# Norm ahead of the input projection: x turned by the host, and a row of norm factors spread by one product, instead of transposes on the chip

### What does this kernel compute?

```python
def rms_norm(x, g):
    y = xf * lax.rsqrt(jnp.mean(xf * xf, axis=-1, keepdims=True) + EPS)
    return y * g

h = rms_norm(x, attn_norm_g[l])
proj = h @ w_in[l]                    # 1024 x 2824
# ... conv, gated delta rule (4 heads), window attention (8 q heads) on proj
x = x + jnp.concatenate([y_a, y_b], axis=-1) @ w_out[l]
x = x + hier_moe(rms_norm(x, ffn_norm_g[l]), ...)   # 16 experts, top 2 in the top group
```

### What was edited?

The host adds an input x_turned, in which each tile's x has the channels in the partitions (eight blocks of 128 channels by 128 tokens); a new tile xT takes it by a transfer of 512 KB per tile. On VectorE scale_x multiplies xT by the gain, computes the factors as before, and multiplies the unit matrix by them into a diagonal (rstd_diag, in a free half of X); x itself is not scaled. On TensorE one product of ones with the diagonal puts the row of 128 factors into all partitions of bank 0, and copy_hT multiplies xT by that row. This product stands in level 5 behind projection piece 5, the transposes stood behind v0. The first projection piece's weights are loaded in two halves with a semaphore of their own. Two masks change place for room: key_mask shares lg_sums, and upper_strict is made late in the projection's room. Two waits on own semaphores become steps of a counter.

```diff
         def _(sp):
             sp.dma_start(xt[:, :], x[0, 0:P, :]).then_inc(L.x_loaded, 16)
+            sp.dma_start(xT[:, :, :], x_turned[0]).then_inc(L.xT_loaded, 16)
+
             def load_w(c):
                 c0, n = CHUNKS[c]
+                if c == 0:
+                    n //= 2
+                    sp.dma_start(w_sb[:, :, 0:n], w_in[0, :, 0:n].rearrange("(k p) n -> p k n", p=P)).then_inc(half_w_loaded, 16)
+                    c0 = n
...
             def load_x(t):
                 if later(t):
-                    sp.wait_ge(F.h_turned, t)
+                    sp.wait_ge(F.ssx_ready, t)
                     sp.dma_start(xt[:, :], x[0, bass.ts(t, P), :]).then_inc(L.x_loaded, 16)
+                    sp.wait_ge(F.hT_ready, 2 * t)
+                    sp.dma_start(xT[:, :, :], x_turned[t]).then_inc(L.xT_loaded, 16)
...
-            def turn_h(t):
-                pe.wait_ge(F.h_scaled, t + 1)
-                if not isinstance(t, int) or t:
-                    pe.wait_ge(F.chunk_copied, 6 * t)
-                for k in range(KD):
-                    ins = turn(pm[k // 4][:, (k % 4) * P:(k % 4 + 1) * P], xt[:, k * P:(k + 1) * P])
-                ins.then_inc(F.h_turned, 1)
+            def spread_rstd(t):
+
+                pe.wait_ge(F.rstd_ready, t + 1)
+                if later(t):
+                    pe.wait_ge(F.chunk_copied, 6 * t - 1)
+                mm(pm[0][:, 0:P], ones[:, :], rstd_diag).then_inc(F.rstd_spread, 1)
...
             def start(t):
-                turn_h(t)
+                spread_rstd(t)
                 project(t, 0)
...
                         ahead(5)
+                        if nn is not None:
+                            spread_rstd(nn)
...
                 ins.then_inc(B.v0_done, 1)
-                if nn is not None:
-                    turn_h(nn)
...
                 def scale_x(self):
-                    v.wait_ge(F.ssx_ready, self.t + 1)
-                    rsqrt(self.scale_step, fs[:, 1:2], fs[:, 2:3], fs[:, 3:4], fs[:, 0:1], 1.0 / D)
-                    v.tensor_scalar(xt[:, :], xt[:, :], fs[:, 1:2], None, ALU.mult).then_inc(F.h_scaled, 1)
...
-                def copy_hT(self):
-                    v.wait_ge(F.h_turned, self.t + 1)
+                    v.wait_ge(L.xT_loaded, 16 * self.t + 16)
                     if not later(self.t):
                         v.wait_ge(L.gain1_loaded, 16)
+                    self.scale_step(v.tensor_tensor(xT[:, :, :], xT[:, :, :], wide(gain1[:, :]), ALU.mult))
+                    v.wait_ge(F.ssx_ready, self.t + 1)
...
+                    rsqrt(self.scale_step, fs[:, 1:2], fs[:, 2:3], fs[:, 3:4], fs[:, 0:1], 1.0 / D)
+                    v.tensor_scalar(rstd_diag, ident[:, :].rearrange("p (a n) -> p a n", a=2), fs[:, 1:2], None,
+                                    ALU.mult).then_inc(F.rstd_ready, 1)
...
+                def copy_hT(self):
+                    v.wait_ge(F.rstd_spread, self.t + 1)
                     for b in range(2):
-                        v.tensor_tensor(hT[:, 4 * b:4 * b + 4, :], heads(pm[b]), wide(gain1[:, 4 * b:4 * b + 4]),
-                                        ALU.mult).then_inc(F.hT_ready, 1)
+                        v.tensor_tensor(hT[:, 4 * b:4 * b + 4, :], xT[:, 4 * b:4 * b + 4, :],
+                                        pm[0][:, 0:P].unsqueeze(1).broadcast_to([P, 4, P]), ALU.mult).then_inc(F.hT_ready, 1)
...
-    by_row = {}
+    by_row = {"x_turned": np.asarray(inputs["x"])[0].reshape(NT, P, KD, P).transpose(0, 3, 2, 1)}
```

More of the change, by code:

```diff
@@ L62, with build @@
 NSMALL = 11
-VF, VS, VB, VL = 17, 12, 39, 12
+VF, VS, VB, VL = 17, 13, 40, 12
 BIG = 1e30
-def build(nc, x, attn_norm_g, w_in, conv_w, a_log, dt_bias, out_norm_g, q_norm_g, k_norm_g, sinks,
+def build(nc, x, x_turned, attn_norm_g, w_in, conv_w, a_log, dt_bias, out_norm_g, q_norm_g, k_norm_g, sinks,
           w_out, ffn_norm_g, b_group, b_expert, w_router, w_gate_up, w_down, out, dbg=None):
@@ L86, in build @@
         upper = sb("upper", [P])
-        upper_strict = sb("upper_strict", [P])
         level_mask = sb("level_mask", [len(LEVELS), CH])
@@ L101, in build @@
         pick_sums, lg_sums = sb("pick_sums", [NL]), sb("lg_sums", [P])
-        key_mask = sb("key_mask", [P])
+        key_mask = lg_sums
         xt = sb("xt", [D])
         hT = sb("hT", [KD, P])
+        xT = sb("xT", [KD, P])
         pqkv = sb("pqkv", [3 * HP])
@@ L127, in build @@
         Y = sb("Y", [H, P])
+        rstd_diag = X[:, 0:2, CH:P]
         Xd, Yd, a10T = X[:, :, 0:CH], Y[:, :, 0:CH], Y[0:CH, :, CH:P]
@@ L164, in build @@
         iota_f, row_f = part(P), part(TOPK, NT)
+        upper_strict = part(P)
         over = part(NE, RANKS - 2)
@@ L230, in wide @@
             return ap4.unsqueeze(2).broadcast_to([P, ap4.shape[1], n])
-        L = sems("gain1_loaded consts_loaded masks_made weights_ready dve_consts x_loaded xr_loaded mid_stored masked")
+        L = sems("gain1_loaded consts_loaded masks_made weights_ready dve_consts x_loaded xT_loaded xr_loaded mid_stored masked")
+        half_w_loaded = ctx.enter_context(nc.semaphore("half_w_loaded"))
         w_loaded = [ctx.enter_context(nc.semaphore(f"w_loaded{c}")) for c in range(NC_)]
         wo_loaded = ctx.enter_context(nc.semaphore("wo_loaded"))
-        F = sems("ssx_ready h_scaled h_turned hT_ready chunk_done chunk_copied halo_ready conv_step"
+        F = sems("ssx_ready rstd_ready rstd_spread hT_ready chunk_done chunk_copied halo_ready conv_step"
                  " tap_ready conv_done tanh_ready qkvT_ready swa_squared swa_gained qkn_ready u_ready"
@@ L243, in build @@
                  " y_copied z_done zt_done x_updated xT_updated ks_done r_ready v0_done v_ready o2_done kd_ready s_done s_updated"
-                 " o_ready ya_ready swa_turned qT_ready kWin_ready kOld_ready vOld_ready vWin_ready scores_done"
-                 " top_found sc_ready p_ready p_turned pT_ready pv_done sums_done g_ready sink_exp yb_ready y_turned yT_ready out_done"
+                 " o_ready ya_ready swa_turned qT_ready kWin_ready kOld_ready vWin_ready scores_done"
+                 " sc_ready p_ready p_turned pT_ready pv_done sums_done g_ready sink_exp yb_ready y_turned yT_ready out_done"
                  " xm_ready ss2_ready hm_ready hm_turned hT2_ready quarters_done quarters_ready logits_done lg_ready back_step late_step")
@@ L415, in project @@
                         pe.wait_ge(F.hT_ready, 2 * t + 2)
+                        if c and later(t):
+                            pe.wait_ge(F.chunk_copied, 6 * t)
                     else:
@@ L418, in project @@
                     if isinstance(t, int) and t == 0:
-                        pe.wait_ge(w_loaded[c], 16)
+                        pe.wait_ge(w_loaded[c] if c else half_w_loaded, 16)
                 if c < 3:
                     for h in range(H):
+                        if c == t == 0 and h == H // 2:
+                            pe.wait_ge(w_loaded[c], 16)
                         for k in ks:
@@ L478, in rank_ahead @@
                 pe.wait_ge(A.picks, 1)
-                mm(pm[1][:, 0:n], upper_strict[:, :], picks[:, 0:n], True, False)
+                mm(pm[1][:, 0:n], upper_strict, picks[:, 0:n], True, False)
                 mm(pm[1][:, 0:n], ones[:, :], cums[:, 0:n], False, True).then_inc(A.ranked, 1)
@@ L720, in _ @@
             pe.wait_ge(A.rank_ready, 1)
-            mm(pm[1][:, 0:n], upper_strict[:, :], picks[:, AHEAD * NE:], True, False)
+            mm(pm[1][:, 0:n], upper_strict, picks[:, AHEAD * NE:], True, False)
             for t in range(AHEAD, NT - 1):
@@ L1278, in scale_x @@
                 def scale_x(self):
+                    v.wait_ge(L.xT_loaded, 16 * self.t + 16)
+                    if not later(self.t):
+                        v.wait_ge(L.gain1_loaded, 16)
+                    self.scale_step(v.tensor_tensor(xT[:, :, :], xT[:, :, :], wide(gain1[:, :]), ALU.mult))
                     v.wait_ge(F.ssx_ready, self.t + 1)
+                    if not later(self.t):
+                        v.wait_ge(L.masks_made, 1)
                     rsqrt(self.scale_step, fs[:, 1:2], fs[:, 2:3], fs[:, 3:4], fs[:, 0:1], 1.0 / D)
-                    v.tensor_scalar(xt[:, :], xt[:, :], fs[:, 1:2], None, ALU.mult).then_inc(F.h_scaled, 1)
+                    v.tensor_scalar(rstd_diag, ident[:, :].rearrange("p (a n) -> p a n", a=2), fs[:, 1:2], None,
+                                    ALU.mult).then_inc(F.rstd_ready, 1)
                     assert self.scale_count[0] == VS, self.scale_count
                 def copy_hT(self):
-                    v.wait_ge(F.h_turned, self.t + 1)
-                    if not later(self.t):
-                        v.wait_ge(L.gain1_loaded, 16)
+                    v.wait_ge(F.rstd_spread, self.t + 1)
                     for b in range(2):
-                        v.tensor_tensor(hT[:, 4 * b:4 * b + 4, :], heads(pm[b]), wide(gain1[:, 4 * b:4 * b + 4]),
```

(15 more changed lines are left out.)

### Where does the old version spend its time?

How to read it: one execution, slowest core, us unless ns; L and a number is a source line. 1 busy time by engine, 2 the same in 40 slices (tenths; PEclk the granted TensorE clock), 3 DMA queues, 4 the chain that set the end, 5 groups by cost and what they waited for, 6 DMA issues and landing times.

```text
span 1029.0 us, 19086 instructions
## 1 busy us (share of the span) xinstructions
PE 949.5 (92%) x7597; PEld 701.5 (68%) x7597; DVE 591.2 (57%) x1804; ACT 234.8 (23%) x606; POOL 208.5 (20%) x302
## 2 busy tenths in 40 slices
PE   5989999999999999999999987886898999897994
PEld 5687777787687687697696664745666657566571
DVE  2356865774784775775776676885242324343343
ACT  1233233233332331331431340310010001010110
POOL 7010010010010010010010012002434335455542
PEclk9999999999999999999999996895998999899998
DMA  8900101101001001001000072124458658678321
GB/s 310 357 21 2 42 1 42 42 1 43 22 21 42 22 22 42 21 21 42 2 22 25 19 285 104 64 68 164 162 191 310 220 202 289 228 256 319 104 72 44
DMA packets 49299, 109.79 MB, mean 107 GB/s; under 512 B 11047, under 2 KB 12327, under 8 KB 49200
## 3 DMA queue, kind: packets, MB, share of 16 engines
q1 hardware_dynamic: 32880, 82.87, 22.6%
q0 software_dynamic: 14592, 25.22, 7.3%
q10 hardware_dynamic: 1728, 0.31, 0.2%
HBM read 108.35 MB, written 25.17 MB: 130 GB/s over the span
## 4 chain that ended last, share of the span: by engine, by line
PE 87%; DVE 8%; issue 3%; DMA 1%; ACT 1%; POOLq 0%; POOL 0%; ACTq 0%; DVEq 0%
PE pm L394 79%; PE pm L397 7%; DVE X L1472 1%; PE pm L752 1%; DMA qkvT<-h_mid,w_sb 0%; DVE w_sb L1163 0%; DMA xt<-in_x 0%; DVE pqkv L1331 0%; DVE hT L1289 0%; DVE bs L1529 0%; DVE bs L1155 0%; DVE bs L1154 0%; DVE bs L1153 0%; DVE pT L1391 0%; DVE pqkv L1714 0%
## 5 line engine op out<-in xcount | busy, mean ns | idle before, releaser
L394 PEld LDWEIGHTS pm<-hT,w_sb 128*128 128x128 f32 x1544 | 176.2, 194 | 6.3 <-DVE hT L1289 3.4
L394 PE MATMUL pm<-hT,w_sb 128*128 128x128 f32 x1544 | 177.2, 277 | 2.8 <-DVE hT L1289 2.8
L394 PE MATMUL pm<-w_sb,hT 128*128 128x512 f32 (+1 forms) x384 | 145.2, 529 | 0.0
L394 PE MATMUL pm<-wo_sb,pT 128*128 128x512 f32 x256 | 117.3, 606 | 2.1 <-ACT pT L991 1.4
L394 PEld LDWEIGHTS pm<-w_sb,hT 128*128 128x128 f32 x384 | 70.6, 190 | 55.8 <-issue 51.2
L394 PE MATMUL pm<-ctmp,w_sb 128*128 128x128 f32 x768 | 96.8, 285 | 9.5 <-issue 7.7
L1814 POOL TENSOR_TENSOR tail<-tail,rows 128x512 f32<-128x512 f32 x8 | 10.2, 1273 | 453.8 <-ACT aTm L945 453.8
L394 PEld LDWEIGHTS pm<-ctmp,w_sb 128*128 128x128 f32 x768 | 92.1, 199 | 12.9 <-issue 12.3
L1331 DVE SCALAR_TENSOR_TENSOR pqkv<-ci,cw,pqkv 128x128 f32<-128x128 f32 x288 | 77.7, 345 | 18.4 <-ACT pqkv L926 17.9
L394 PEld LDWEIGHTS pm<-wo_sb,pT 128*128 128x128 f32 x256 | 47.6, 194 | 53.6 <-issue 50.4
L1678 DVE TENSOR_TENSOR ci<-pm,gain 128x512 f32<-128x512 f32 x32 | 20.6, 686 | 107.5 <-PE pm L752 68.0
(11 more groups left out here) (307 smaller groups left out, 1520.3 us busy)
## 6 DMA issues: line engine op xcount, KB each, us to landing
w_sb<-in_w_gate_up SPq DMA_DIRECT2D x12, 2048.0 KB
w_sb<-in_w_down SPq DMA_DIRECT2D x12, 1024.0 KB
w_sb<-in_w_in SPq DMA_DIRECT2D x5, 2048.0 KB, 17.6
wo_sb<-in_w_gate_up SPq DMA_DIRECT2D x4, 2048.0 KB
xt<-in_x SPq DMA_DIRECT2D x8, 512.0 KB, 3.4
wo_sb<-in_w_out SPq DMA_DIRECT2D x1, 4096.0 KB, 22.5
sc<-in_x SPq DMA_DIRECT2D x8, 512.0 KB, 3.5
out<-sc SPq DMA_DIRECT2D x8, 512.0 KB, 2.6
```

Source lines behind the costliest of these rows:

```text
L394: return pe.matmul(o_, lhsT=l_, rhs=r_, start=start, stop=stop, skip_group_check=True)
```

### How fast was the old version?

| what | number |
|---|---|
| time, median of 3 runs | 1029.44 us (1024.39 to 1030.12) |
| the profiled execution's own time | 1030.73 us |
| its span | 1029.0 us |
| TensorE matmul busy | 949.5 us (92%) |
| VectorE busy | 591.2 us (57%) |
| chain that ended last, by engine | PE 87%, DVE 8%, issue 3% |
| transposes of x in tile 0: start, time | 9.55 us, 1.94 us for eight |
| scaling of x in tile 0: start, time | 8.36 us, 1.04 us |
| first product of the projection starts | 12.87 us |
| eight transposes of x in a later tile | 1.04 us |

### What was predicted before the run?

TensorE was taken to bind the changed stretch (87% of the chain of waits). Six bodies losing 4.8 us, less 0.3 and 0.5 us won at the starts, gave about +4 us: 1033.3 us, between 1027 and 1038.

### Did it help?

New time over old: 1.0064, so slower.

The changed kernel is slower: 1033.86 us median of 31 runs against 1027.40 us of 31 runs of the kernel before, ratio 1.0064 with a 95% interval of 1.0048 to 1.0081, that is 6.6 us (4.9 to 8.3).

The account below looks back on a forecast made before the run.

Parts of the forecast that it names:

- The eight transposes of each body are free: End of a tile's body: removing 1.04 us of TensorE transposes wins nothing, since they only fill its wait for V.
- The spread costs about 0.25 us per body: Behind the last projection piece, where TensorE never waits: the new product spreading the norm factors costs about 0.25 us.
- Multiplying by the gain and making the diagonal: Level 4, VectorE: about 1.25 us plus 0.2 us replace 0.75 us of scaling; some 0.55 of 0.7 us reach TensorE.
- Six bodies lose 4.8 us: The six bodies that prepare a later tile each lose 0.25 + 0.55 us, 4.8 us together.
- The two starts: Tiles 0 and 1: 0.5 us won by dropping scaling and transposes, 0.3 us by dropping tail-copy wait and transposes.
- About +4 us in all: Whole kernel: losses in the bodies less gains at the starts give about +4 us, forecast 1033.3 us.
- The class that it held likeliest: Whole kernel's time within 0.5% of before, chance 0.54; slower by over 0.5% had 0.32, faster by over 0.5% 0.14.
- The way to a faster kernel: Every tile: V's wait shrinks, VectorE's longer work hides behind the projection, transposes' time is won; 1023 us; over 0.5% faster: 0.14.

### Why was the prediction right?

The change made the kernel slower by 6.6 us (ratio 1.0064, 1.0048 to 1.0081). **The main cause is that the change takes work from TensorE at a place where TensorE waits anyway, and gives VectorE more work in level 4 of the body, where VectorE is what TensorE waits for.** A body, from one to the next, took 80.05 us before and 80.83 us after; of these 0.78 us, 0.56 are VectorE's work in level 4 and 0.22 the new spreading product. With the multiplication by the gain alone moved from level 4 to level 5, where VectorE was idle, the body's period fell from 80.83 to 80.27 us and the kernel took 1027.26 us beside 1025.09 us of the kernel before on that chip, by the ratio 1.9 us above it in place of 6.6. With the spread also moved behind v0 the period was 80.04 us.

- *The eight transposes of each body are free, so that removing them wins nothing.* Right. From the product v0, behind which they stood, to the product that needs V it is 1.94 us with them and 1.94 us without. With eight useless transposes put back there the period stayed at 80.83 us.
- *The spread costs about 0.25 us per body.* Right in kind, 0.22 us in size. Moved alone to the transposes' old place it costs nothing (period 80.62 us).
- *Multiplying by the gain and making the diagonal lengthens VectorE's work in level 4 by 0.7 us, of which 0.55 us reach TensorE.* Right. The gain took 1.22 us and the diagonal 0.29 us where the scaling had taken 0.75 us; from the projection piece of level 4 to the products that read X it is 0.56 us longer. Equal numbers of elements cost more where a product of two tensors replaced a product with one factor per partition: 1.22 against 0.75 us for 128x1024. The Trainium skill, VectorE: DVE Perf Modes, section "Mode 2×_2P", says that in float32 an operation with one tensor operand in SBUF can use both read ports for it, and one with two tensors cannot. The trace agrees in direction; its ratio of 1.6 includes what an instruction costs however small it is (a step on one column took 0.15 us).
- *Six bodies lose 4.8 us.* Nearly: 0.67 us in the first and 0.78 us in each of five, 4.6 us.
- *The two starts win 0.5 and 0.3 us, which add up.* This is the step that came out too large, in both terms. The first product of tile 0 came 0.34 us earlier. From the end of tile 0's first 192 products to the first product of tile 1, the way leads, in the changed kernel, through the convolution's taps on VectorE, the gain, the factors and the spread; it took 20.09 us in place of 20.32, 0.23 us less. That the profile shows 0.32 us at tile 1 and not the sum, 0.57, lies in those 192 products, which took 23.97 us in place of 23.72. They are the same work, and took 23.31 to 23.94 us in the four other kernels that have the change in them, so this part goes with the execution. In place of 0.8 us, 0.3 is won in the profile, and about 0.6 by the two terms.
- *About +4 us in all, 1033.3 us.* The trace has +4.3 us when body 6 begins and +4.4 us when the experts do; the timed runs have 6.6 us, 4.9 to 8.3. So the mechanism accounts for 4.4 us, and where the other 0.5 to 3.9 us lie is not shown. The time from body 6 to the end differs from one execution to the next, as the clock there does; and at the start of tile 1 the clock fell to its lower level in two of the five profiles that have the change in them, which cost 1.63 us each time. Whether the change has a part in either stays open. With both costs undone at once (the gain in level 5, the spread behind v0) the period was 80.04 us, as before the change (80.05), and the ratio 0.9995 (0.9977 to 1.0014), so no such rest is seen there. That the forecast of the absolute time came within 0.6 us is luck: it started from a median of 1029.44 us of three runs, where 31 runs give 1027.40, and this made up for most of what the sum lacked. The class that it held likeliest, within 0.5%, did not come: 0.64% slower lies in the one to which it gave 0.32.
- *The way to a faster kernel, with the work on VectorE hidden and the transposes' time won in every tile, 1023 us.* It did not happen, and not even with VectorE's work hidden and the spread free does the body get shorter (80.04 us against 80.05): the product that needs V then started 1.95 us after v0, as long as V's own chain takes.

### What carries over to other kernels?

Before taking work from the busiest engine, read what stands on both sides of it: if the next instruction starts just when another engine's result arrives, the work was filler and its removal turns into a wait (here 0.78 us idle in place of eight transposes). Price what the change adds by the place where it lands: the same 1.22 us multiplication cost 0.56 us per body in a level in which TensorE ends up waiting for VectorE, and nothing one level later, where VectorE was idle for 2.43 us. When two profiled spans agree though the medians do not, subtract stage by stage: a stable period, here of 80 us and the same from body to body within 0.01 us, shows differences of some hundredths of a microsecond that single spans, up to 14 us apart among the runs of the changed kernel alone (1025.8 to 1040.2 us), hide.

### What did the runs show of the hardware that was not expected?

The end of the program took different times in different executions. From the first expert to the end, the profiled execution of before took 321.7 us, that of after 316.8 us, and those of the kernels with the gain moved, the spread moved, transposes added and both moves 316.1, 316.9, 316.7 and 316.2 us. One profile of each kernel cannot tell whether the change or the execution makes these 5 us. But the kernel with both moves, which has the rest of the change in it, was timed like the kernel before (0.9995), and the profiled execution of before lay 3.3 us above its median, so most of it should lie in that execution. The granted clock in such stretches differs in both directions: from 840 to 900 us it was 0.94 of full speed before and 1.00 after, from 900 to 960 us 0.94 and 0.91. From body 6 to the first expert the six profiles took between 167.7 and 171.0 us. Over the timed runs of the changed kernel the shortest span, 1025.8 us, has a mean granted clock of 0.972, the longest, 1040.2 us, one of 0.954.

In two kernels the granted clock also fell near the start, at the beginning of tile 1's projection. The same stretch of the changed kernel, then of the one with transposes put back (us; engines' busy time; then PEclk, the share of full speed, DMA share and GB/s):

```profile
59.00:61.00 2.00, 2.00 (x20) 2.00 (x20) 1.96 (x4) 1.31 (x1) 1.99 (x3) 1.00 0.15 61
```

```profile
59.00:61.00 2.00, 2.00 (x11) 2.00 (x11) 2.00 (x4) 1.04 (x1) 1.93 (x3) 0.51 0.05 18
```

It is 1.00 in one and 0.51, the lower of the clock's two levels (1.2 GHz in place of 2.4), in the other; in the kernel with the spread moved it is 0.50 from 57 to 59 us. The stretch lies ahead of the first place in which these kernels differ in what TensorE does. Ahead of it TensorE had mostly waited: from the end of tile 0's projection to tile 1's first product, 2.8 us in the changed kernel, it ran only the spread, 0.49 us; the kernel before ran its transposes there, 1.07 us in 3.0. Whether the change, by leaving TensorE less to do there, makes the fall more frequent is not shown; with the same instructions the changed kernel's own profile has none. It cost the two kernels 1.63 us each (16.19 us for 128 products in place of 14.56), and is the reason why the experiments are judged by the period and not by the time at which body 6 begins.
